# Split one-pass products by output columns, attention by key group, scaling on ScalarE and gates by DMA in the attention half of a two-layer backbone

## The diff under test

The attention half up to the first residual is rewritten; the code behind norm 1 is as it was, apart from the order of three weight splits at its start.

- **QKV and output projection** use split operands and `three`. `aT` is split after norm 0 (`round_first`, `rest_first`); the weights come as ten 1 MB halves (512 rows by 512 columns; six of `w_qkv`, four of `w_o`), each rounded on ScalarE (`round_w`) and its rest taken on VectorE (`rest_w`). QKV runs by output columns: keys and values, then the queries of key group 0, then of group 1; inside a column block first the upper half of the rows for all four token tiles, then the lower.
- **Head norms** are made block by block (token tile and column block) while later blocks multiply. The squares are summed on ScalarE straight from PSUM; the gains of latent tokens are folded into rotary tables `rope_g`.
- **Attention** goes by key group: all four token tiles of group 0, then of group 1. The transposes `Q` of group 1's queries, the modulation's columns `C` and the first quarter of the output projection, `W`, are items of `TSEQ`. The scaling of the probabilities is on ScalarE, straight behind the next pair's exponential. `O` moves to ring `v`; its result is split into `o_hi` (ScalarE) and `o_lo` (VectorE).
- **Gates**: GpSimd writes the gate rows to DRAM and reads them back into all partitions of `modb`, by DMA.
- The first four `w_mod` units have a buffer each; the other eight go through `modb`, a free stretch and `WR`.

```diff
-            for i in range(3 * T):          # TensorE, QKV
-                t, cc = i // 3, i % 3
-                last = accumulate(bank, [(aT[:, k, t * P:t * P + P], w[:, k, :]) for k in range(KD)])
+            for ci in range(3):
+                for hf in range(2):
+                    hi, lo = w_half(2 * ci + hf)
+                    pe.wait_ge(a0lo_ready, 2 * hf + 2)
+                    for i, t in enumerate(TO):
+                        last = three(bank, [((a0_hi[:, 4 * hf + k, t_], a_lo[:, 4 * hf + k, t_]), (hi[:, k, :], lo[:, k, :]))
+                                            for k in range(4)], hf == 0, hf == 1)
+            norm_act(0, after_chunk=round_first)             # ScalarE; the nine parameter loads stand here
+            for h in range(3):
+                round_w(h)
+            for ci in range(3):
+                for i in range(T):
+                    take_block(T * ci + i)
+                    if i:
+                        block_root(T * ci + i - 1)
+                block_root(T * ci + T - 1)
+                for h in ((3, 4), (5, 6), ())[ci]:
+                    round_w(h)
...
             for kind, m in TSEQ:                             # ScalarE, attention
                 if kind == "S":
                     nc.scalar.activation(pbuf[...], a_bank(...), ACT.Exp, ...)
+                    if m >= 1:
+                        scale_probs(m - 1)
                 elif kind == "O":
-                    nc.scalar.activation(oT[...], a_bank(...), ACT.Copy).then_inc(a_free, 1)
+                    act.wait_ge(v_full, att_v[kind, m] + 1)
+                    nc.scalar.activation(o_hi[...], v_bank(...), ACT.Copy).then_inc(ohi_ready, 1)
+            round_w(8)
+            act.wait_ge(v_full, att_v["T", NPAIR - 1] + 1)
+            round_w(9)
...
-            mod_gates(0)                                     # TensorE, behind attention
-            for i in range(2 * T):
-                last = accumulate(bank, [(oT[:, k, t * P:t * P + P], w[:, k, :]) for k in range(KD)])
+            w = w_half(7)
+            pe.wait_ge(v_free, att_v["O", NPAIR // QG - 1] + 1)
+            for t in range(T):
+                out_product(a_bank(a0["wo"] + t), t, 1, w, False, True).then_inc(a_full, 1)
+            for hf in range(2):
+                w = w_half(8 + hf)
+                for t in range(T):
+                    last = out_product(v_bank(g) if hf else open_v(g), t, hf, w, hf == 0, hf == 1)
...
+            for t in range(T):                               # VectorE, behind attention
+                residual(a0["wo"] + t, t, 0, 0, 15360, (a_full, a_free, a_bank))
+            for v in range(2):
+                rest_weights(v, 0, 0)
+            for t in range(T):
+                residual(v0["wo"] + t, t, 1, 0, 16384).then_inc(h_ready, 1)
```

More of the change, by code:

```diff
@@ L1076, in normalise @@
-            def normalise(m):
+            half = HD // 4
+            for i, gain in enumerate((kg_b, qg_b)):
+                nc.vector.tensor_tensor(rope_g[:, i, 0, :, :], rope_c, gain[:, :].unsqueeze(1).to_broadcast([P, LT, HD]), ALU.mult)
+                s5 = rope_s.rearrange("p t (a b i) -> p t a b i", a=2, b=2)
+                d5 = rope_g[:, i, 1, :, :].rearrange("p t (a b i) -> p t a b i", a=2, b=2)
+                g4 = gain[:, :].rearrange("p (a b i) -> p a b i", a=2, b=2)
+                for a in range(2):
+                    for b in range(2):
+                        last = nc.vector.tensor_tensor(d5[:, :, a, b, :], s5[:, :, a, b, :],
+                                                       g4[:, a, 1 - b, :].unsqueeze(1).to_broadcast([P, LT, half]), ALU.mult)
@@ new lines, in blocks, with q_by_head @@
+            def blocks(ci):
+                for i in range(T):
+                    block_mean(T * ci + i)
+                    if i:
+                        block_norm(T * ci + i - 1)
+                block_norm(T * ci + T - 1)
+            def q_by_head(g, h0, t):
+                dve.wait_ge(v_full, g + 1)
+                nc.vector.tensor_copy(qT[:, h0:h0 + 4, t * P:t * P + P], v_bank(g).rearrange("p (h q) -> p h q", h=4))\
+                    .then_inc(v_free, 1)
+            blocks(0)
@@ L1210, in _ @@
             dve.wait_ge(bias_in, 64)
-            for v in range(1, 3):
-                rest_weights(v, 0, 0)
+            rest_weights(2, 0, 0)
             dve.wait_ge(facc_zero, 1)
@@ L1651, in at_ready @@
                 pe.wait_ge(a_free, a0[f"norm{n}"] + 4)
-            pe.wait_ge(csil_ready, 1)
-            pe.wait_ge(zeroed, 3)
-            bank = open_v(v0["mod0"])
-            for u4 in range(4):
-                n = first["mod0"] + u4
-                last = mod_products(bank[:, u4 * P:u4 * P + P], unit(n).rearrange("p (k n) -> p k n", k=KD))
-                if u4 < 3:
-                    last.then_inc(unit_used, 1)
-            last.then_inc(v_full, 1)
-            pe.wait_ge(modr_ready, 1)
@@ L1706, in _ @@
-            pe.wait_ge(modr_ready, 9)
-            mod_columns(1, v0["mod0t"])
-            mod_columns(2, v0["mod0t"] + 1)
-            mod_gates(0)
-            pe.wait_ge(a_free, a0["attn"] + n_s + n_o)
-            for i in range(2 * T):
-                t, hf = i // 2, i % 2
-                g = v0["wo"] + i
-                bank = open_v(g)
-                w = unit(first["wo"] + hf).rearrange("p (k n) -> p k n", k=KD)
-                last = accumulate(bank, [(oT[:, k, t * P:t * P + P], w[:, k, :]) for k in range(KD)])
-                last.then_inc(v_full, 1)
@@ L1734, in three, with w_half @@
                 return last
+            pe.wait_ge(csil_ready, 1)
+            pe.wait_ge(zeroed, 3)
+            bank = open_v(v0["mod0"])
+            for u4 in range(4):
+                pe.wait_ge(mod0_in[u4], 16)
+                last = mod_products(bank[:, u4 * P:u4 * P + P], mod0_units[u4])
+            last.then_inc(v_full, 1)
+            pe.wait_ge(modr_ready, 1)
+            mod_columns(0, v0["mod0"] + 1)
+            norm_pe(0)
+            def w_half(h):
+                pe.wait_ge(wlo_ready, h + 1)
+                return tuple(w_r[:, w_slot(h), x_, :].rearrange("p (k n) -> p k n", k=4) for x_ in (1, 0))
```

541 lines of the change are left out of this document (331 added, 210 removed).

## What the kernel has to compute

```python
mod = silu(c) @ w_mod[0] + b_mod[0]              # 6 vectors of 1024, one set for each kind of token
a = rms_norm(h) * gain * (1 + scale) + shift     # norm 0
q, k, v = split(a @ w_qkv)                       # 1024 x 1536: 8 query heads, 2 key and 2 value heads of 128
q, k = rms_norm(q) * q_g, rms_norm(k) * k_g      # over each head; latent tokens then get a 2-D rotary turn
p = softmax(q k^T / sqrt(128))                   # latent rows see all 512 keys, context rows the 256 context keys
h = h + gate1 * ((p v) @ w_o)                    # 1024 x 1024
a = rms_norm(h) ...                              # norm 1, then the dense SwiGLU
```

## Where the time went without the edit

| | us |
|---|---|
| median of 3 runs (lowest, highest) | 2262.68 (2261.76, 2262.9) |
| span of the profiled execution | 2261.7 |
| TensorE busy in it | 2125.3 (94%) |
| VectorE, ScalarE busy | 1471.2, 1059.3 |
| first product of the dense layer | 316.2 after the start |

### One profiled run, no edit

How to read it: one execution, slowest core, us unless ns; L and a number is a source line. 1 busy time by engine, 2 the same in 40 slices (tenths; PEclk the granted TensorE clock), 3 DMA queues, 4 the chain that set the end, 5 groups by cost and what they waited for, 6 DMA issues and landing times.

```text
span 2261.7 us, 28281 instructions
## 1 busy us (share of the span) xinstructions
PE 2125.3 (94%) x10704; PEld 1651.1 (73%) x10704; DVE 1471.2 (65%) x1331; ACT 1059.3 (47%) x1012; POOL 75.8 (3%) x43
## 2 busy tenths in 40 slices
PE   5978979999999979998997999999999999999996
PEld 3444558888888868884945887878787887878785
DVE  1256144434444377659926888888888888888786
ACT  2023132222222243341314777676777677676774
POOL 0000000000000010004400000000000000000000
PEclk8999999999999999999997999999999999999998
DMA  9045035434443122341033999989899999989994
GB/s 320 0 170 193 11 125 174 168 134 144 137 159 130 57 73 83 106 149 75 1 112 140 361 346 336 368 316 373 312 371 334 349 349 336 372 309 366 325 372 154
DMA packets 235336, 492.49 MB, mean 218 GB/s; under 512 B 10056, under 2 KB 51432, under 8 KB 235272
## 3 DMA queue, kind: packets, MB, share of 16 engines
q1 hardware_dynamic: 231848, 490.46, 60.9%
q10 hardware_dynamic: 3232, 1.03, 0.2%
q0 software_dynamic: 192, 0.10, 0.0%
HBM read 490.51 MB, written 1.05 MB: 217 GB/s over the span
## 4 chain that ended last, share of the span: by engine, by line
PE 64%; issue 24%; DVE 8%; ACT 2%; DMA 1%; POOL 1%; SPq 0%; ACTq 0%; DVEq 0%; PEldq 0%; POOLq 0%
PE PS L1994 13%; PE PS L1998 12%; PE PS L1997 12%; PE PS L1596 9%; PE PS L1943 3%; PE PS L1731 2%; PE PS L1733 2%; PE PS L1732 2%; PE PS L1988 1%; DMA slab<-in_w_mod 1%; DVE m_lo L1426 1%; PE PS L1609 1%; PE PS L2041 1%; ACT m_hi L890 1%; PE PS L1881 1%
## 5 line engine op out<-in xcount | busy, mean ns | idle before, releaser
L1426 DVE TENSOR_TENSOR m_lo<-m_raw,m_hi 128x2048 fp32r<-128x2048 f32 x336 | 751.7, 2287 | 163.2 <-ACT m_hi L890 162.2
L890 ACT ACTIVATE m_hi<-m_raw 128x2048 fp32r<-128x2048 f32 x336 | 619.3, 1907 | 48.8 <-DMA m_raw<-in_moe_w_gate 37.8
L1994 PE MATMUL PS<-m_hi,xe_hi 128*128 128x512 f32 x896 | 354.6, 396 | 10.0 <-DVE m_lo L1426 6.0
L1998 PE MATMUL PS<-m_hi,xe_lo 128*128 128x512 f32 x896 | 349.7, 390 | 0.0
L1997 PE MATMUL PS<-m_lo,xe_hi 128*128 128x512 f32 x896 | 349.5, 390 | 0.0
L1994 PEld LDWEIGHTS PS<-m_hi,xe_hi 128*128 128x128 f32 x896 | 168.7, 188 | 49.2 <-DVE m_lo L1426 8.9
L1997 PEld LDWEIGHTS PS<-m_lo,xe_hi 128*128 128x128 f32 x896 | 168.8, 188 | 36.3 <-issue 1.9
L1998 PEld LDWEIGHTS PS<-m_hi,xe_lo 128*128 128x128 f32 x896 | 168.7, 188 | 35.5
L1994 PE MATMUL PS<-m_hi,hT_hi 128*128 128x512 f32 x448 | 179.2, 400 | 0.0
L1731 PE MATMUL PS<-a_hi,f_hi 128*128 128x512 f32 x448 | 175.4, 391 | 3.1 <-DVE a_lo L1142 1.9
L1998 PE MATMUL PS<-m_hi,hT_lo 128*128 128x512 f32 x448 | 174.9, 390 | 0.0
(11 more groups left out here) (273 smaller groups left out, 3061.4 us busy)
## 6 DMA issues: line engine op xcount, KB each, us to landing
m_raw<-in_moe_w_gate SPq DMA_DIRECT2D x112, 1024.0 KB, 5.2
m_raw<-in_moe_w_up SPq DMA_DIRECT2D x112, 1024.0 KB, 5.3
m_raw<-in_moe_w_down SPq DMA_DIRECT2D x112, 1024.0 KB, 5.0
slab<-in_w_mod SPq DMA_DIRECT2D x24, 2048.0 KB, 8.5
s_raw<-in_ssd_w_in SPq DMA_DIRECT2D x20, 1024.0 KB, 5.2
f_raw<-in_ffn_w_gate SPq DMA_DIRECT2D x14, 1024.0 KB, 5.0
f_raw<-in_ffn_w_up SPq DMA_DIRECT2D x14, 1024.0 KB, 5.0
f_raw<-in_ffn_w_down SPq DMA_DIRECT2D x14, 1024.0 KB, 4.9
```

The source lines that it names most:

```text
L890: nc.scalar.activation(m_hi[:, v % HS_, :], m_raw[:, v % RS, :], ACT.Copy).then_inc(moe_hi, 1)
L1426: nc.vector.tensor_tensor(m_lo[:, v % RS, :], m_raw[:, v % RS, :], m_hi[:, v % HS_, :].bitcast(F32), ALU.subtract)\
L1994: ins = nc.tensor.matmul(bank, hi, w_hi, start=start, stop=False)
L1998: return nc.tensor.matmul(bank, lo, w_hi, start=False, stop=stop)
```

## Measured

New time over old: 0.978, so faster.

| | before | after |
|---|---|---|
| median (lowest, highest), us | 2262.22 (2261.07, 2262.9), 4 runs | 2211.93 (2210.35, 2214.53), 4 runs |
| span of the profiled execution | 2261.7 | 2212.5 |
| first product of the dense layer | 316.2 | 266.2 |

The ratio is 0.978, with a 95% interval of 0.9766 to 0.9794. The median fell by 50.3 us where 45.6 were forecast; the profiled spans differ by 49.2. The first view is again the windows by stage, now of the changed kernel, with the columns of the earlier trace rows. The windows are: up to the end of norm 0, the time without a product, QKV at the lower of the clock's two levels (0.50, 1.2 GHz), the rest of QKV, attention, output projection, norm 1, and all that follows.

What follows compares the result with a forecast made beforehand. Only the first 316 of 2261.7 us are touched, bound by product price and 15.4 us of scaling waits. Start +12.2, QKV -12.2, gap -15.6, attention +0.1, gates -7.9, projection -20.8, dense start -1.4 gave 2217, range 2206 to 2231.

Steps and rivals of the forecast that it cites:

- Price of a product: TensorE: one-pass products cost 0.2265 us each, three 0.68, against 0.83 for a float32 product; stationary loads lie beside the products.
- third rival: QKV and projection: stationary loads do not hide, 0.186 us on each of 480 products, 89 us more, 2306; chance 0.03.
- Start of QKV: Ahead of QKV: roundings, nine loads, weight rounding and rest in series put the first product at 59.0, 12.2 later.
- Attention: First score to last O: 80.7 work, 5.0 head, 5.5 clock and starved batches, 1.5 at O; 92.7 us.
- Wait at the head: Start of attention: VectorE still has the last head norms, first transpose 10.5 behind, TensorE idle 5.0 us.
- Clock and starved context batches: Attention: the clock may fall in the head's idle time and two context batches starve; 5.5 us for both.
- Waits at `O`: Attention: TensorE's own work mostly covers the 3.9 us chain after an O, so O costs 1.5 in all.
- fourth rival: Better than forecast: parameter loads hide (-4.5) and the clock holds at the head of attention (-4), 2208; chance 0.08.
- latent batches of 10.5 to 11 us from O to O: Attention: a sign that would show the forecast right, the spacing of O in latent batches in the trace.
- first rival: Attention stays chained: VectorE and ScalarE pass each O in turn, 15.4 us of waits stay, 8.4 more, 2226; chance 0.20.
- Gates and projection: After attention: the 7.9 us gates stretch goes; the projection takes 34.3 with 1.7 of waiting, against 55.1.
- second rival: Feeding fails: a weight half, modulation unit or gates come late, one or two waits of 4 to 8 us, 2227; chance 0.14.

Runs made afterwards that it cites:

- experiment 1: Changed kernel with the nine parameter loads moved on ScalarE's queue from ahead of the first three weight roundings to behind them; 2206.91 us.
- the repeat: The changed kernel run again, unedited, beside the experiments; 2210.74 us, ratio 0.9773.
- experiments 4: Changed kernel with 118 identity transposes added on TensorE in the idle time between norm 0 and the first split product; 2210.26 us.
- experiment 10: Changed kernel with later parameter loads, early first weight-half rounding, reordered end of attention, and 36 identity transposes ahead of QKV; 2192.89 us.
- experiment 5: Changed kernel with the quarter W of the output projection issued behind the last O instead of among the last four pairs; 2211.37 us.
- Experiment 3: Changed kernel with the scaling of the probabilities back on VectorE, behind the reciprocal of the same pair; 2216.73 us.
- the second trace with VectorE: Unedited repeat of the changed kernel with the scaling back on VectorE; 2215.05 us, ratio 0.9789.
- Experiment 6: Changed kernel with layer 0's gate rows spread by 32 TensorE products and eight ScalarE copies again instead of DMAs through DRAM; 2219.24 us.
- experiment 7: Changed kernel with later parameter loads, plus first weight half rounded ahead of the writes of aT and its rest taken early; 2200.61 us.

## Afterwards

### Why the prediction was right, and where it was not

**Price of a product: right.** Of the 144 products of the projection the first stands at 217.78 and the last at 250.29, so that one takes 32.51 / 143 = 0.227 us, each with a stationary operand of its own. The third rival, loads that do not hide, is refuted by that. The Trainium skill (TensorE: Matmul & The Clock Gate, Back-to-back issue gap) has 216 ns for the isolated product; by that the 143 steps would take 30.9 us, an estimate. The trace shows 32.5.

**Start of QKV: right.** ScalarE's four roundings, the nine issues, one rounding and one rest stood in series as the forecast had them (51.0, 54.5 and 59.0 against 50.56, 53.98 and 58.32), and experiment 1 shows that the loads were part of it. One link was not in the forecast: the last of the four roundings waited 0.53 us for VectorE's last write of `aT`, which stands behind two rests. In the repeat the same series began 1.5 earlier, because norm 0 did. The Trainium skill (DMA: Bandwidth & Descriptors, Issuing engines are not separate DMA queues) calls the time a sequencer takes to initiate a DMA usually small beside the transfer. Load by load the trace agrees, 0.40 to 0.60 us to issue and 3.5 to 6.3 us to landing, for loads of at most 256 KB; but nine issues in a row put 3.5 us on the path of ScalarE's next rounding.

**QKV: right.** 70.4 for 70.3, no wait inside it. At the full clock it takes 68.1 (experiments 4 and 10), against 68.2 by the forecast's 65.2 + 3.0; the idle time costs 2.3, against 2.1.

**Attention: the term that was mis-sized**, 87.5 for 92.7. Its parts, from the forecast and from the trace:

- TensorE's work: 80.7 forecast, 81.8 measured (84.45 less the 2.68 of waiting, at the full clock, experiment 10).
- Wait at the head: 5.0 forecast, 2.68 measured. The step that failed was "ScalarE frees the last block 2.4 after its product, and VectorE then has three norms in hand (3.4 + 1.7 + 1.7)": it started the norms only when ScalarE had freed the last block. (End to end its terms give 9.2 and not the 8.1 that it writes; neither was measured.) VectorE was at the norms while ScalarE still emptied the last block: it began them 0.3 ahead of the end of QKV's last product, and one with rotary turn took 3.1, one without 1.55, 6.2 in all where 6.8 were forecast. VectorE at the head (the first row starts the norm of the last latent block, the next two those of the context blocks, the last is the first row maximum; attention begins at 128.70):

```profile
128.41 0.17 DVE L1178 RECIPROCAL qsum<-qsum 128x4 f32<-128x4 f32 x1
...
131.54 0.17 DVE L1178 RECIPROCAL qsum<-qsum 128x4 f32<-128x4 f32 x1
...
133.08 0.17 DVE L1178 RECIPROCAL qsum<-qsum 128x4 f32<-128x4 f32 x1
...
134.62 0.75 DVE L1231 TENSOR_REDUCE stat<-PS 128x1 f32<-128x256 f32 x2
```

  The first maximum stands 5.9 behind the last product and not 8.1; from it to the first transpose are 2.5, for which 2.4 were forecast.
- Clock and starved context batches: 5.5 forecast, a figure put down without a sum behind it, and the largest part of the miss. The clock in the first 20 us was 0.91 (1.8 us lost, an estimate from 20 x 0.09) in the profile and 1.00 in the repeat; there was no starved batch in either. The first 20 us of attention, the changed kernel first, its repeat second:

```profile
128.70:148.70 20.00, 17.32 (x245) 13.56 (x244) 16.55 (x42) 14.17 (x40) 0.00 (x0) 0.91 0.73 253
```

```profile
127.63:147.63 20.00, 17.06 (x249) 12.62 (x248) 17.54 (x44) 14.49 (x40) 0.00 (x0) 1.00 0.79 278
```

- Waits at `O`: 1.5 forecast, 0.87 measured ahead of the last `O` and nothing at the others.

So attention went partly the way of the fourth rival: its "the clock holds at the head of attention" came nearly true, its "the parameter loads hide" did not, and the measured 2211.9 lies between the forecast's 2217 and that rival's 2208.

The reason given for the cheap `O`, TensorE's own work, is borne out by experiment 5 in kind but not in size: with W taken away the waits rose by 2.3 and not by 3 to 5. The mark "latent batches of 10.5 to 11 us from O to O" was wrong: the two latent `O` of the first key group stand 8.56 apart, and so do the context ones. (Those of the second group stand 10.86 apart, 201.74 and 212.60, but with 24 products of W between them, some 5.5 us, and no `M`.) Behind a latent `O` stand the four scores of the batch after it, which here are context scores; the sum over all batches was right within 1.1, its split was not.

**What removed the 25 waits.** The first rival, attention that stays chained, falls with the waits above. The forecast took the scaling's move to ScalarE and the three pairs between score and transpose together. Experiment 3 takes the engine back and leaves the place in the list: attention changes by -0.6 and +1.0 us. Nor is it how much VectorE has to do: there it is busy 63.9 us in attention and holds TensorE up for the scaling once, in the kernel before 51.8 us and 25 times. In the kernel before, VectorE scaled pair m - 3 right ahead of its transpose; now a pair is scaled two pairs ahead of its transpose, on ScalarE behind the next pair's exponential, on VectorE (experiment 3) behind the next pair's maximum. The traces show what that is worth: before, a scaling ended some 0.15 us ahead of its transpose in most pairs (184.57 and 184.71), in the second trace with VectorE at least 1.1 us ahead from the fifth pair on (156.03 and 157.68). So the place in the list, on the same engine, goes with the slack; but the filling work between the pairs moved in the same change, and the place alone was not tried.

**Gates and projection: right.** Experiment 6 gives the gates 7.2 us where they were undone, against 7.0: the 7.9 of the forecast less the 0.9 of the columns, which stayed. The projection took 34.5 with its wait of 1.50, against 34.3 with 1.7. The second rival, a late weight half, unit or gate, did not happen: no row of waits names one (the repeat has a single one of 0.24 us for a modulation unit).

**Dense start and what follows.** The dense layer's second weight half no longer waits, as forecast (1.4). "Behind it nothing changes" held for the code but not for the profiled execution, which lost 2.2 us there. It is where the mixer begins: over the 100 us that start 480 us behind the first dense product the granted clock was 0.91 with 449 records of TensorE, and 0.95 with 459 in the kernel before; ten records at 0.2265 are 2.3 us. The mixer's first products, the changed kernel first, the kernel before second:

```profile
785.00:790.00 5.00, 5.00 (x20) 4.05 (x19) 4.48 (x5) 1.00 (x2) 0.00 (x0) 0.83 0.00 0
```

```profile
836.00:841.00 5.00, 5.00 (x24) 4.13 (x23) 4.48 (x5) 1.84 (x3) 0.00 (x0) 1.00 0.00 0
```

The step from span to median was taken as 1.0. A run's time lies about 2.0 above its own span (2214.53 and 2212.5 in the profiled run), and that run was the slowest of its four, 2.6 above their median. That the forecast of 2217 was 5.1 us high and attention 5.2 is therefore partly chance: the other steps up to the dense layer took 0.6 off, 2.2 came back behind it, and the step from span to median took 1.6 off.

### What to carry to other kernels

Splitting operands for cheaper products pays what the products save less what the splitting puts ahead of the first of them; look for idle time of the splitting engine before its data is needed (here, with the loads moved as well, 4 us of gain became 15), and keep DMA issues out of the queue between two steps of such a chain. Work moved off a waited-for engine can be worth little if its place in the list already gives it time: undo the engine and the order apart (here only the engine was undone). When two engines feed the head of a stage, add up what each has in hand at the same moment rather than one behind the other.

### What the runs showed of the hardware

DMA issues on ScalarE's queue hold up what stands behind them and not what runs beside them: nine issues of 0.40 to 0.60 us cost 3.47 us ahead of the roundings and no wait when they stood behind them (experiment 1).

The low clock falls differently in executions of the same code. In the profile of the changed kernel and in that of the repeat, the four transposes of the modulation's columns ahead of norm 0 (records of the same line) took

```profile
39.24 1.12 PE L1767 MATMUL PS<-const,mod_all 128*128 128x128 f32 x4 [0.95 <-DVEq L1129]
```

```profile
39.35 0.66 PE L1767 MATMUL PS<-const,mod_all 128*128 128x128 f32 x4 [0.95 <-DVEq L1129]
```

and QKV began at 58.32 in the one and at 56.86 in the other. Nine runs of the changed kernel lie between 2206.8 and 2214.5, nine of the kernel before, beside the last four experiments, between 2261.0 and 2263.5. A difference of 2 to 4 us between two of these kernels is therefore better read from stages than from medians. Even 4.5 us without a product ahead of QKV left the clock at 0.72 over its first 6 us (experiment 7), and 36 transposes of the identity in that gap left it at 1.00 (1.6 us of QKV).
